# The step of a copy out of PSUM: in the write or in the read

## The chip, the cores and the metric

The kernel runs on the 8 cores of one Trainium2 chip. Each core has its own instruction streams: TensorE (PE, with its weight loads as PEld), VectorE (DVE), ScalarE (ACT), GpSimd (POOL) and SyncE (SP), which here only issues transfers. The metric is the time of the slowest core in microseconds. There is no exchange between cores.

## The reference

One layer of a decoder over a prompt of 2,048 rows (plus 16 meta rows) and, on each core, 128 decode rows, at a model width of 1,024:

```
proj   = xn @ w_in + b_in          # columns: u | glu_a | glu_b | gate_a | gate_b
glu    = glu_a * sigmoid(glu_b)
conv   = silu(layer_norm(depthwise_conv31(glu)))    -> pb = conv @ w_b_out + b
ssm    = S5 scan of u, gelu, GLU                    -> pa = za @ w_a_out
merged = sigmoid(gate_a) * pa + sigmoid(gate_b) * pb
x      = LN1(alpha * x + merged @ w_o + b_o)
x      = LN2(alpha * x + squared_relu_mlp(x))
```

The change touches the evacuation of three of the projections: glu (both halves), gate_a and gate_b.

## The kernel before, in words

Each core holds one sequence: 2,192 tokens in five tiles, t = 0 to 4, of 440 tokens (the last 432, of which 128 are decode rows). Activations lie features on partitions, tokens along the free dimension.

The normalised input XB is kept **by shift**: the tokens whose number leaves the same remainder by 4 lie together, so a tile is four runs of 110 tokens. The products of XB (`dense_xb`, L1167) write their PSUM bank in the same order. Everything behind wants plain order: GL (the GLU's output, stored to DRAM by `glu_store` for the convolution) and the gates in G16. So the copy out of the bank changes the order.

- `in_order(ap)` (L541) is a view of a plain row of tokens as four runs with a step of 4 elements, 8 bytes in bf16.
- `shifts(bank, t)` (L537) is a view of the bank as four runs of neighbours. Between them the first word of a token and the next token's lie 110 words, 440 bytes, apart.

**GLU stage** (the calls G0 to G4). Per tile and chunk k of 8, PE does 16 matmuls into two banks, ga_ and gb_. ACT takes gb_ through a sigmoid into SG, bf16, in the bank's order. DVE's `glu` (L1870) then computes (ga_ + bias) * SG into GL, reading its bank and SG by shift and writing with the step of 4. Between these calls each engine runs other pieces of the program, in an order written out by hand: DVE the statistics, the normalisation and half of the copies of the input's LayerNorm (`entry_stats`, `entry_norm`, `entry_tr`), set-up arithmetic of the SSM (`pre_...`), the copies of `ssm_in` and, in G3, four `run_step` calls of the scan's first tile. After the fourth of these POOL's `scan_carry(0)` can begin. U0, the chunks of u for tiles 0 and 1, comes between G1 and G2; U1, for the others, after G4. There are six banks in rotation. A matmul that takes a bank waits for the evacuation of the product six places before (`bank`, L1094), and that is how a late DVE stops PE.

**Convolution**, 40 chunks, then **gate_b** (GB), 40 chunks: PE does 8 matmuls, ACT one sigmoid from the bank into gb(t). Beside them the convolution's LayerNorm runs: squares on DVE (L1951), sums on PE (L1258, L1259), ACT's square of the mean and root, then DVE's normalisation (L1975, L1976), then ACT's silu. ACT changes its function table between sigmoid, root and silu.

**BO** is the product of the convolution's output, **gate_a** (GA) again 40 chunks with one sigmoid each, then come the SSM's output, two more products, the output projection and the MLP (from about 1,025 us to the end).

Of the kernel before, what the change touches and what calls it, by code (L numbers as in the profile page):

```python
# [9 lines left out]
AF = mybir.ActivationFunctionType  # L10
ALU = mybir.AluOpType
# [129 lines left out]
def view(t, off, dims):  # L141
    full = t[:]
    pstep = full.ap[0][0]
    npart = full.ap[0][1]
    return bass.AP(full.tensor, off, [[pstep, npart]] + [[s, c] for s, c in dims])
# [5 lines left out]
NT_OF = [440, 440, 440, 440, 432]  # L151
# [21 lines left out]
def unit_places():  # L173

    return [(20 * u + 4 * t + o, t, 4 * u + o) for u in range(2) for t in range(NTI) for o in range(4)]
# [140 lines left out]
BANK = {k: i % 6 for i, k in enumerate(BANK_ORDER)}  # L316
# [3 lines left out]
def build():  # L320
# [37 lines left out]
    PE, ACT, DVE, POOL, SP = nc.tensor, nc.scalar, nc.vector, nc.gpsimd, nc.sync  # L358
# [28 lines left out]
    SG = K.sb("SG", [128, 2, NTMAX], BF16)  # L387
# [99 lines left out]
    GL = K.sb("GL", [128, NCH, NTMAX], BF16)  # L487
    U01 = K.sb("U01", [128, 2, 32 * NHMAX], BF16)
    GNEW = K.sb("GNEW", [128, NCH, 128], BF16)
# [15 lines left out]
    PS = PSUM_g.__enter__()  # L505
# [17 lines left out]
    def V(name, k=None):  # L523
        o = VOFF[name]
        if k is None:
            return o
        return VECS[:, o + k:o + k + 1]
# [9 lines left out]
    def shifts(bank, t):  # L537

        return PS[:, bank, 0:NT_OF[t]].rearrange("p (s h) -> p s h", s=4)

    def in_order(ap):  # L541

        return ap.rearrange("p (h s) -> p s h", s=4)

    def xb_piece(kc, c0, rows):
        return view(XB, kc * NTOT + c0 // 4, [(NHTOT, 4), (1, rows // 4)])

    def ga(t):
        return view(G16, 7040 * t, [(NT_OF[t], 8), (1, NT_OF[t])])

    def gb(t):
        return view(G16, 7040 * t + 8 * NT_OF[t], [(NT_OF[t], 8), (1, NT_OF[t])])
# [33 lines left out]
    def new_tokens(t):  # L586

        ns = NSAMP_TOK if t == LAST else 0
        return ns, NT_OF[t] - ns
# [23 lines left out]
    def sig(name, per=8):  # L613
        return Sig(nc, name, per)
# [6 lines left out]
    A_SQE, A_TR, A_U, A_SG, A_SI, A_CV = sig("a_sqe", 1), sig("a_tr", 1), sig("a_u", 32), sig("a_sg"), sig("a_si", 4), sig("a_cv", 40)  # L621
    A_GB, A_GA, A_SO, A_WG = sig("a_gb", 40), sig("a_ga", 40), sig("a_so", 64), sig("a_wg", 40)
# [3 lines left out]
    D_VAR, D_XN, D_TR, D_U, D_GLU, D_SI = sig("d_var", 1), sig("d_xn", 1), sig("d_tr", 1), sig("d_u", 32), sig("d_glu"), sig("d_si", 4)  # L626
# [786 lines left out]
    def act_program():  # L1413
        def act(out, in_, func, bias=None, scale=1.0):
            if bias is None:
                return ACT.activation(out=out, in_=in_, func=func, scale=scale)
            return ACT.activation(out=out, in_=in_, func=func, bias=bias, scale=scale)  # L1417
# [15 lines left out]
        def entry_step(g, k):  # L1433
            if k == ENTRY_SQRT:
                entry_sqrt(g)
            if 0 <= k - ENTRY_TR < len(PIECES[g]):
                entry_tr(PIECES[g][k - ENTRY_TR])
# [7 lines left out]
        def pre_b(stage, k):  # L1445
            if (stage, k) in PRE_B_PAD:
                e8 = PRE_B_PAD[stage, k]
                for ri in range(2):
                    ACT.wait_ge(*(G_PRB, D_PRB)[ri].at(0, e8))
                    if e8 == 0:  # L1450
                        ACT.wait_ge(*G_ZERO.at(0))
                    if e8 >= 2:
                        ACT.wait_ge(*P_PB.at(0, 2 * (e8 - 2) + 1))
                    pads(WPE[:, e8 % 2, ri].rearrange("p q h (g c) -> p h q g c", g=2), TA[:, ri], A_PADB, e8, ri)
            if (stage, k) in PRE_B_PE:
                e8 = PRE_B_PE[stage, k]
                if e8 >= 2:
                    ACT.wait_ge(*AT["wt", e8 - 2])
                for q2 in range(2):
                    b = BANK["pb", 0, 2 * e8 + q2]  # L1460
                    ACT.wait_ge(*P_PB.at(0, 2 * e8 + q2))
                    act(WTE[:, e8 % 2, 2 * q2:2 * q2 + 2, :, :].rearrange("p q k m -> p (q k m)"),
                        PS[:, b, :].bitcast(BF16), AF.Copy).then_inc(*A_PB.inc(0, 2 * e8 + q2))
# [30 lines left out]
        def ssm_in(stage, k):  # L1494
            if (stage, k) not in SSM_IN:
                return
            t, w = SSM_IN[stage, k]
            nk, j = NT_OF[t] // TC, 2 * w
            ACT.wait_ge(*P_SI.at(t, j))
            if t > 0:  # L1500
                ACT.wait_ge(*G_SCAN.at(t - 1))
            elif w == 0:
                ACT.wait_ge(*gz_out.last())
                ACT.wait_ge(*AT["cw", 1])
            act(XH[:, 4 * j:4 * j + 4, :, 0:nk], PS[:, BANK["si", t, j], 0:8 * nk].rearrange("p (q r k) -> p q r k", q=4, r=2),
                AF.Copy).then_inc(*A_SI.inc(t, w))
# [44 lines left out]
        for t in range(NTI):  # L1551
            nt = NT_OF[t]
            for k in range(8):
                ACT.wait_ge(*P_GLU.at(t, k))
                if 8 * t + k >= 2:
                    ACT.wait_ge(*D_GLU.at((8 * t + k - 2) // 8, (k - 2) % 8))
                act(SG[:, k % 2, 0:nt], PS[:, BANK["gb_", t, k], 0:nt], AF.Sigmoid, V("b_in", 16 + k)).then_inc(*A_SG.inc(t, k))
                if t < LAST:
                    entry_step(t + 1, k - LATER[t + 1])
                if t == 0 and k == 0:  # L1560
                    ACT.wait_ge(*D_FR.at(0))
                    act(SINT, FS, AF.Sin, scale=6.283185)
                    act(COST, FCc, AF.Sin, scale=6.283185).then_inc(*A_SIN.inc(0))
                pre_b(f"G{t}", k)
                ssm_in(f"G{t}", k)
            if t == 1:
                for i in range(U_CHUNKS[0]):
                    u_chunk(0, i)
                    pre_b("U0", i)
# [8 lines left out]
        for k in range(40):  # L1578
            c, t = divmod(k, 5)
# [9 lines left out]
        for k, t, oc in unit_places():  # L1589
            ACT.wait_ge(*P_GB.at(0, k))  # L1590
            if k == 0:
                for e in (6, 7):
                    ACT.wait_ge(*AT["cs", e])
                    ACT.wait_ge(*AT["kw", e])
            act(in_order(gb(t)[:, oc, :]), shifts(BANK["gb", 0, k], t), AF.Sigmoid, V("b_in", 32 + oc)).then_inc(*A_GB.inc(0, k))
            conv_ln(k)
            ssm_in("GB", k)
        for k in range(40):
# [1 line left out]
            ssm_in("BO", k)  # L1600
        for k, t, oc in unit_places():
            ACT.wait_ge(*P_GA.at(0, k))
            act(in_order(ga(t)[:, oc, :]), shifts(BANK["ga", 0, k], t), AF.Sigmoid, V("b_in", 24 + oc)).then_inc(*A_GA.inc(0, k))
            ssm_in("GA", k)
        for k in range(64):
            j, tp = divmod(k, 8)
# [42 lines left out]
    def dve_program():  # L1649
        TTm = DVE.tensor_tensor  # L1650

        def dv(ins):
            ins.then_inc(*DS.inc())
            DVE.wait_ge(*DS.last())
# [214 lines left out]

        def glu(t, c):  # L1870
            ns, npr = new_tokens(t)
            a = shifts(BANK["ga_", t, c], t)
            g = SG[:, c % 2, 0:NT_OF[t]].rearrange("p (s h) -> p s h", s=4)
            DVE.wait_ge(*A_SG.at(t, c))
            if t > 0:
                DVE.wait_ge(*AT["gl", t - 1, c])
            if t == LAST:
                DVE.wait_ge(*AT["hist"])
                dv(DVE.scalar_tensor_tensor(out=in_order(GNEW[:, c, :]), in0=a[:, :, 0:32], scalar=V("b_in", 8 + c),
                                            in1=g[:, :, 0:32], op0=ALU.add, op1=ALU.mult))  # L1880
                DVE.tensor_copy(out=GLUS[:, c, :, GOFF:GOFF + TC], in_=GNEW[:, c, :].rearrange("p (s t) -> p s t", t=TC))
            DVE.scalar_tensor_tensor(out=in_order(GL[:, c, 0:npr]), in0=a[:, :, ns // 4:], scalar=V("b_in", 8 + c),  # L1882
                                     in1=g[:, :, ns // 4:], op0=ALU.add, op1=ALU.mult).then_inc(*D_GLU.inc(t, c))

        def ssm_in(stage, k):
            if (stage, k) not in SSM_IN:
# [171 lines left out]
        for k, t, oc in unit_places():  # L2058
# [3 lines left out]
                                     in1=gb(t)[:, oc, :], op0=ALU.add, op1=ALU.mult).then_inc(*D_BO.inc(0, k))  # L2062
# [17 lines left out]
        for k, t, oc in tile_places():  # L2080
            nt = NT_OF[t]
            tmp = (LNA, LNB)[k % 2]
            DVE.wait_ge(*P_AO.at(0, k))
            if k == 0:
# [4 lines left out]
                in0=PS[:, BANK["ao", 0, k], 0:nt].rearrange("p (t k) -> p k t", t=TC),  # L2089
                in1=ga(t)[:, oc, :].rearrange("p (k t) -> p k t", t=TC), op=ALU.mult).then_inc(*D_AO.inc(0, k))  # L2090
# [42 lines left out]
        for kind, i in WO_F1:  # L2133
            if kind == "wo":
                for n, r in enumerate(ROWS_OF[i]):
# [4 lines left out]
                    for h in range(2):  # L2140
                        DVE.wait_ge(*P_WO.at(0, 2 * r + h))
                        DVE.scalar_tensor_tensor(out=half(r, h), in0=half(r, h), scalar=RS[:, 2, r + 1:r + 2],
                                                 in1=PS[:, BANK["wo", 0, 2 * r + h], :], op0=ALU.mult, op1=ALU.add).then_inc(
# [59 lines left out]
    sp_program()  # L2203
    pool_program()
    act_program()
    pe_program()
    dve_program()
# [96 lines left out]
```

## Time and profile before

| what | value |
|---|---|
| median of 3 runs | 1637.32 us (1634.11 to 1776.46) |
| the profiled execution, its own time | 1643.05 us |
| its span on the slowest core (core 5) | 1642.0 us |
| spans of the eight cores | 1618.4 to 1642.0 us |
| PE busy | 1296.5 us (79%) |
| DVE busy | 907.5 us (55%) |
| ACT busy | 514.4 us (31%) |
| POOL busy | 375.3 us (23%) |
| chain that ended last | PE 51%, DVE 22%, DMA 10%, issue 8%, ACT 4%, POOL 3% |

The busy shares are means over stages with very different limits. Each stage has to be read by itself: the stretches, the waits in them and the chain of waits through them. All windows below are microseconds from the first instruction of core 5.

### The profile page before, as it was taken

What the parts mean: (1) busy time and instruction counts of PE and PEld (TensorE: products, weight loads), DVE (VectorE), ACT (ScalarE), POOL (GpSimd) and SP (SyncE); (2) the same over time, 40 slices, a digit from 0 to 9 for tenths busy, and PEclk for the clock granted to TensorE, in tenths of its full rate; (3) what the DMA queues carried; (4) which work ended last, traced back from release to release, by engine and by line L of the source; (5) the groups of instructions that cost most, each with busy time, mean ns of one, the idle gap of its engine ahead of it and who ended that gap; (6) DMA issues with size and microseconds to landing.
All of it is one profiled execution on the core that took longest, in us unless ns stands there. A gap on an engine that the chain in (4) does not pass through costs nothing.

```text
span 1642.0 us, 29309 instructions; the slowest of 8 cores (1618.4 to 1642.0 us)
## 1 busy us (share of the span) xinstructions
PE 1296.5 (79%) x11094; PEld 706.6 (43%) x11094; DVE 907.5 (55%) x1552; ACT 514.4 (31%) x829; POOL 375.3 (23%) x369
## 2 busy tenths in 40 slices
PE   3648778664644677777985999889899999999995
PEld 2326544443332343334454455344544544544442
DVE  5776478247749247865000369886633233234886
ACT  2337432111232567721773420022301401401322
POOL 4314103606501809800810000000000000000434
PEclk8779999788776787989897999999999999999998
DMA  9724541587896462115557523400222112112112
GB/s 179 176 58 131 151 139 41 140 203 194 183 203 165 103 151 39 34 40 125 166 174 203 111 60 133 104 9 19 52 52 44 35 26 52 27 26 52 78 65 77
DMA packets 58822, 164.80 MB, mean 100 GB/s; under 512 B 14623, under 2 KB 31199, under 8 KB 50333
## 3 DMA queue, kind: packets, MB, share of 16 engines
q1 hardware_dynamic: 44461, 102.73, 20.7%
q0 software_dynamic: 6160, 41.44, 14.6%
q10 hardware_dynamic: 8064, 18.77, 5.5%
q8 instruction: 91, 1.49, 0.4%
q14 instruction: 46, 0.38, 0.1%
HBM read 162.56 MB, written 38.72 MB: 123 GB/s over the span
## 4 chain that ended last, share of the span: by engine, by line
PE 51%; DVE 22%; DMA 10%; issue 8%; ACT 4%; POOL 3%; ACTq 1%; DVEq 1%; SPq 0%; POOLq 0%
PE PS L1163 18%; PE PS L1181 16%; PE PS L1172 6%; PE PS L1359 4%; DMA X<-sgsc 2%; PE PS L1195 2%; DMA WSL<-winsc 2%; DMA XJ<-usc 2%; DVE CSE L1849 1%; DVE XH L1657 1%; DMA WA<-winsc 1%; DVE XH L1915 1%; DMA W<-wall 1%; DVE SCR L1912 1%; DVE SCR L1657 1%
## 5 line engine op out<-in xcount | busy, mean ns | idle before, releaser
L1181 PE MATMUL PS<-WSL,H 128*128 128x512 bf16 x1088 | 241.5, 379 | 9.0 <-DVE H L2100 9.0
L1417 ACT ACTIVATE H<-PS,VECS 128x432 bf16<-128x432 f32 (+1 forms) x160 | 98.4, 623 | 311.2 <-PE PS L1163 311.2
L1172 PE MATMUL PS<-XB,WSL 128*128 128x440 bf16 (+1 forms) x800 | 166.1, 366 | 24.5 <-DMA W<-wall 8.2
L973 POOL DMA_DIRECT2D WSL<-wall x26 | 14.6, 560 | 747.3 <-PE PS L1181 312.1
L1181 PEld LDWEIGHTS PS<-WSL,H 128*128 128x128 bf16 x1088 | 106.0, 98 | 138.4 <-issue 11.0
L2174 DVE TENSOR_TENSOR R<-PS,R 128x512 f32<-128x512 f32 x136 | 94.0, 691 | 124.1 <-PE PS L1181 124.1
L2100 DVE TENSOR_TENSOR H<-H 128x432 bf16<-128x432 bf16 (+1 forms) x160 | 69.8, 446 | 127.4 <-ACT H L1417 126.6
L1163 PE MATMUL PS<-X,WSL 128*128 128x432 bf16 (+1 forms) x640 | 122.5, 353 | 5.6 <-DVE X L2156 5.6
L1243 PE MATMUL PS<-X,WSL 128*32 128x440 bf16 (+1 forms) x1280 | 82.2, 407 | 55.5 <-DMA X<-sgsc 33.9
L1172 PEld LDWEIGHTS PS<-XB,WSL 128*128 128x128 bf16 x800 | 79.2, 100 | 104.7 <-issue 41.6
L1163 PE MATMUL PS<-X,WS 128*128 128x432 bf16 (+1 forms) x640 | 119.6, 347 | 0.0
L1172 PE MATMUL PS<-XB,W 128*128 128x440 bf16 (+1 forms) x480 | 105.8, 376 | 9.4 <-DVE GL L1882 9.4
L1417 ACT ACTIVATE G<-PS,VECS 128x440 bf16<-128x440 f32 (+1 forms) x80 | 94.5, 1246 | 27.3 <-PE PS L1172 27.2
L1195 PE MATMUL PS<-XB,WSL 128*32 128x220 bf16 (+1 forms) x2048 | 72.5, 300 | 26.1 <-issue 14.4
L1163 PEld LDWEIGHTS PS<-X,WSL 128*128 128x128 bf16 x640 | 63.1, 99 | 63.4 <-issue 10.1
L1163 PEld LDWEIGHTS PS<-X,WS 128*128 128x128 bf16 x640 | 62.6, 98 | 55.0
L1243 PEld LDWEIGHTS PS<-X,WSL 128*32 128x32 bf16 x1280 | 43.3, 113 | 83.7 <-issue 72.4
L1172 PEld LDWEIGHTS PS<-XB,W 128*128 128x128 bf16 x480 | 49.6, 104 | 59.4 <-issue 24.7
L1163 PE MATMUL PS<-CVN,WSL 128*128 128x440 bf16 (+1 forms) x320 | 63.2, 358 | 13.2 <-ACT CVN L1417 12.0
L1195 PEld LDWEIGHTS PS<-XB,WSL 128*32 128x32 bf16 x2048 | 55.1, 102 | 40.2 <-issue 29.2
L1882 DVE SCALAR_TENSOR_TENSOR GL<-PS,VECS,SG 128x440 bf16<-128x440 f32 (+1 forms) x40 | 45.1, 1136 | 49.4 <-ACT SG L1417 47.5
L1181 PE MATMUL PS<-WSL,MX 128*128 128x512 bf16 x272 | 64.3, 378 | 0.0
(213 smaller groups left out, 2062.7 us busy)
## 6 DMA issues: line engine op xcount, KB each, us to landing
WSL<-wall POOLq DMA_DIRECT2D x26, 1024.0 KB, 11.4
X<-gsc ACTq DMA_DIRECT2D x24, 523.0 KB, 15.2
WSL<-winsc SPq DMA_DIRECT2D x12, 1024.0 KB, 9.5
WA<-winsc SPq DMA_DIRECT2D x8, 1024.0 KB, 6.4
XS<-xp SPq DMA_DIRECT2D x15, 512.0 KB, 9.3
R<-xp SPq DMA_DIRECT2D x15, 512.0 KB, 5.5
yp<-R SPq DMA_DIRECT2D x15, 512.0 KB, 2.7
WS<-wall POOLq DMA_DIRECT2D x5, 1024.0 KB, 9.3
```

The lines of the kernel that those rows point to most:

```text
L1163: ins = MM(PS[:, b, 0:nt], lhsT=wm[:, kc, o4 * 128:(o4 + 1) * 128], rhs=rhs[:, kc, :], start=(kc == 0), stop=(kc == 7))
L1172: ins = MM(shifts(b, t), lhsT=wm[:, kc, o4 * 128:(o4 + 1) * 128], rhs=x[:, kc], start=(kc == 0), stop=(kc == 7))
L1181: ins = MM(PS[:, b, :], lhsT=cols(act, 128 * r, 128)[:, kc, :], rhs=wm[:, kc, :], start=(kc == 0 and bias is None), stop=(kc == 7))
L1195: ins = MM(PS[32 * s:32 * s + 32, b, qq * n:(qq + 1) * n], lhsT=wmat("in", q // 16)[:, kc, 32 * (q % 16):32 * (q % 16) + 32], rhs=view(XB, ...
L1243: ins = MM(PS[op, b, ns:nt], lhsT=lhsT, rhs=xv[:, jj, TOK0[t] + 4 * g:TOK0[t] + 4 * g + npr], start=(g == 0 and t < LAST), stop=(g == 7), ...
L1359: ins = MM(PS[:, b, 0:NT_OF[t]].rearrange("p (t k) -> p t k", t=TC), lhsT=wm[:, kc, 128 * (oc % 4):128 * (oc % 4) + 128], rhs=zt(t)[:, kc] ...
L1417: return ACT.activation(out=out, in_=in_, func=func, bias=bias, scale=scale)
L1657: dv(TTm(out=out, in0=a, in1=b, op=op))
L1849: ins = TTm(out=dst[sl, :, :, gm, :], in0=p0[sl], in1=p1[sl], op=ALU.add if ri == 0 else ALU.subtract)
L1882: DVE.scalar_tensor_tensor(out=in_order(GL[:, c, 0:npr]), in0=a[:, :, ns // 4:], scalar=V("b_in", 8 + c), in1=g[:, :, ns // 4:], op0=ALU.a ...
L2100: TTm(out=h, in0=h, in1=h, op=ALU.mult).then_inc(*D_HD.inc(q, k))
L2174: TTm(out=half(r, h), in0=PS[:, BANK["f2", q, 2 * r + h], :], in1=half(r, h), op=ALU.add).then_inc(*D_F2.inc(q, 2 * r + h))
```

## The change

The two views swap sides. Two helpers are added: `fours(ap)` sees a plain row as groups of four neighbouring tokens, which is contiguous in memory; `bank_tokens(bank, t)` sees the bank in the order of tokens, so that each next element is read 110 words further on and every fourth goes back to a new column.

- The sigmoid of gb_ into SG (L1557) reads with the step and writes SG in plain order. Before, it had no step on either side.
- `glu` reads its bank with the step, reads SG in plain order, and writes GL (and, for the decode rows, GNEW) in plain order.
- The sigmoids of gate_b and gate_a read with the step and write straight on.

Data, counts of instructions, their order on every engine, semaphores and transfers stay as they are. The entry's copies (`xb_piece`) are not touched.

```diff
--- before.py
+++ after.py
@@ -541,6 +541,14 @@
     def in_order(ap):
 
         return ap.rearrange("p (h s) -> p s h", s=4)
+
+    def fours(ap):
+
+        return ap.rearrange("p (h s) -> p h s", s=4)
+
+    def bank_tokens(bank, t):
+
+        return shifts(bank, t).rearrange("p s h -> p h s")
 
     def xb_piece(kc, c0, rows):
         return view(XB, kc * NTOT + c0 // 4, [(NHTOT, 4), (1, rows // 4)])
@@ -1554,7 +1562,7 @@
                 ACT.wait_ge(*P_GLU.at(t, k))
                 if 8 * t + k >= 2:
                     ACT.wait_ge(*D_GLU.at((8 * t + k - 2) // 8, (k - 2) % 8))
-                act(SG[:, k % 2, 0:nt], PS[:, BANK["gb_", t, k], 0:nt], AF.Sigmoid, V("b_in", 16 + k)).then_inc(*A_SG.inc(t, k))
+                act(fours(SG[:, k % 2, 0:nt]), bank_tokens(BANK["gb_", t, k], t), AF.Sigmoid, V("b_in", 16 + k)).then_inc(*A_SG.inc(t, k))
                 if t < LAST:
                     entry_step(t + 1, k - LATER[t + 1])
                 if t == 0 and k == 0:
@@ -1592,7 +1600,7 @@
                 for e in (6, 7):
                     ACT.wait_ge(*AT["cs", e])
                     ACT.wait_ge(*AT["kw", e])
-            act(in_order(gb(t)[:, oc, :]), shifts(BANK["gb", 0, k], t), AF.Sigmoid, V("b_in", 32 + oc)).then_inc(*A_GB.inc(0, k))
+            act(fours(gb(t)[:, oc, :]), bank_tokens(BANK["gb", 0, k], t), AF.Sigmoid, V("b_in", 32 + oc)).then_inc(*A_GB.inc(0, k))
             conv_ln(k)
             ssm_in("GB", k)
         for k in range(40):
@@ -1600,7 +1608,7 @@
             ssm_in("BO", k)
         for k, t, oc in unit_places():
             ACT.wait_ge(*P_GA.at(0, k))
-            act(in_order(ga(t)[:, oc, :]), shifts(BANK["ga", 0, k], t), AF.Sigmoid, V("b_in", 24 + oc)).then_inc(*A_GA.inc(0, k))
+            act(fours(ga(t)[:, oc, :]), bank_tokens(BANK["ga", 0, k], t), AF.Sigmoid, V("b_in", 24 + oc)).then_inc(*A_GA.inc(0, k))
             ssm_in("GA", k)
         for k in range(64):
             j, tp = divmod(k, 8)
@@ -1869,18 +1877,18 @@
 
         def glu(t, c):
             ns, npr = new_tokens(t)
-            a = shifts(BANK["ga_", t, c], t)
-            g = SG[:, c % 2, 0:NT_OF[t]].rearrange("p (s h) -> p s h", s=4)
+            a = bank_tokens(BANK["ga_", t, c], t)
+            g = fours(SG[:, c % 2, 0:NT_OF[t]])
             DVE.wait_ge(*A_SG.at(t, c))
             if t > 0:
                 DVE.wait_ge(*AT["gl", t - 1, c])
             if t == LAST:
                 DVE.wait_ge(*AT["hist"])
-                dv(DVE.scalar_tensor_tensor(out=in_order(GNEW[:, c, :]), in0=a[:, :, 0:32], scalar=V("b_in", 8 + c),
-                                            in1=g[:, :, 0:32], op0=ALU.add, op1=ALU.mult))
+                dv(DVE.scalar_tensor_tensor(out=fours(GNEW[:, c, :]), in0=a[:, 0:32, :], scalar=V("b_in", 8 + c),
+                                            in1=g[:, 0:32, :], op0=ALU.add, op1=ALU.mult))
                 DVE.tensor_copy(out=GLUS[:, c, :, GOFF:GOFF + TC], in_=GNEW[:, c, :].rearrange("p (s t) -> p s t", t=TC))
-            DVE.scalar_tensor_tensor(out=in_order(GL[:, c, 0:npr]), in0=a[:, :, ns // 4:], scalar=V("b_in", 8 + c),
-                                     in1=g[:, :, ns // 4:], op0=ALU.add, op1=ALU.mult).then_inc(*D_GLU.inc(t, c))
+            DVE.scalar_tensor_tensor(out=fours(GL[:, c, 0:npr]), in0=a[:, ns // 4:, :], scalar=V("b_in", 8 + c),
+                                     in1=g[:, ns // 4:, :], op0=ALU.add, op1=ALU.mult).then_inc(*D_GLU.inc(t, c))
 
         def ssm_in(stage, k):
             if (stage, k) not in SSM_IN:
```

## Rows read from the trace of the kernel before

**Rows 1.** Stretches: us; busy us of PE, PEld, DVE, ACT, POOL; clock; DMA share; GB/s.

```profile
30.00:145.00 115.00, 73.99 (x412) 40.46 (x416) 77.05 (x175) 42.20 (x73) 27.66 (x16) 0.79 0.53 129
184.00:271.00 87.00, 71.86 (x543) 40.91 (x542) 63.41 (x90) 27.57 (x52) 0.00 (x0) 0.94 0.33 105
566.00:665.00 99.00, 79.58 (x582) 40.58 (x575) 60.05 (x85) 71.24 (x77) 53.63 (x42) 0.86 0.37 83
783.00:841.00 58.00, 57.53 (x296) 29.13 (x296) 1.76 (x4) 44.69 (x36) 41.43 (x54) 0.95 0.45 140
```

**Rows 2.** Groups of DVE by shape: count | busy us, mean ns | idle before.

```profile
L1882 DVE SCALAR_TENSOR_TENSOR GL<-PS,VECS,SG 128x440 bf16<-128x440 f32 x32 | 37.9, 1197 | 49.4 <-ACT SG L1417 47.5 <-DVE XH L1915 0.7 <-DVE SM L1657 0.4
...
L2061 DVE SCALAR_TENSOR_TENSOR G<-PS,VECS,G 128x440 bf16<-128x440 f32 x32 | 21.5, 673 | 12.9 <-PE PS L1163 12.2 <-DVE XH L1915 0.5 <-DVE PS L1962 0.3
...
L1976 DVE TENSOR_TENSOR LN<-LN,PS 128x440 f32<-128x440 f32 x32 | 19.6, 612 | 3.3
...
L2088 DVE TENSOR_TENSOR LNA<-PS,G 128x440 f32<-128x440 f32 x16 | 9.8, 613 | 1.6 <-PE PS L1163 0.6
```

**Rows 3.** Groups of ACT by shape, the same columns.

```profile
L1417 ACT ACTIVATE G<-PS,VECS 128x440 bf16<-128x440 f32 x64 | 76.6, 1250 | 25.4 <-PE PS L1172 25.3
...
L1417 ACT ACTIVATE XB<-PS,VECS 128x128 bf16<-128x128 f32 x68 | 25.4, 459 | 21.7 <-PE PS L1116 21.7
...
L1417 ACT ACTIVATE SG<-PS,VECS 128x440 bf16<-128x440 f32 x32 | 19.9, 627 | 66.1 <-PE PS L1172 65.1 <-DVE GL L1882 0.9
...
L1417 ACT ACTIVATE X<-PS,VECS 128x128 bf16<-128x128 f32 x4 | 1.5, 461 | 0.0
```

**Rows 4.** PE's waits, 30 to 300 us: total us, times, longest.

```profile
PE PS L1116 <- DVE XS L1686: 31.0, 6, 12.7
PE PS L1172 <- DVE GL L1882: 15.3, 6, 4.4
```

**Rows 5.** Chain that ended last, 30 to 145 us: start, us, what.

```profile
40.69 0.64 ACT SG L1417
41.42 0.06 DVE GL L1882
...
122.93 5.12 PE PS L1172 x16
```

**Rows 6.** The same chain, 184 to 345 us.

```profile
205.24 2.99 PE PS L1172 x16
...
225.60 0.64 ACT SG L1417
...
264.44 1.18 DVE GL L1882
...
271.41 0.74 POOL SCR L979
...
316.04 0.25 POOL HCAR L1021
```

**Rows 7.** The same chain, 340 to 470 us.

```profile
445.62 26.12 DMA X<-sgsc
```

**Rows 8.** ACT in order of time, gate_b's stretch: start, us, what [idle before].

```profile
603.15 1.25 ACT L1417 ACTIVATE G<-PS,VECS 128x440 bf16<-128x440 f32 x1 [1.06 <-PE PS L1172]
604.64 1.24 ACT L1417 ACTIVATE G<-PS,VECS 128x440 bf16<-128x440 f32 x1 [0.23 <-PE PS L1172]
...
615.28 3.23 ACT L1417 ACTIVATE G<-PS,VECS 128x440 bf16<-128x440 f32 x3
618.23 0.64 ACT L1416 ACTIVATE LNA<-PS 128x440 f32<-128x440 f32 x1
```

**Rows 9.** PE in order of time, the same stretch.

```profile
615.89 0.35 PE L1259 MATMUL PS<-G,ONESB 128*128 128x440 bf16 x1
...
636.54 0.53 PE L1258 MATMUL PS<-CVN,ONESB 128*128 128x440 bf16 x1 [4.03 <-DVE G L1951]
```

**Rows 10.** ACT's waits, 783 to 841 us, gate_a's stretch.

```profile
ACT G L1417 <- PE PS L1172: 14.1, 36, 4.4
```

## Prediction

> **What bounds the kernel now.** I read the busy time by stretch first, then the groups by shape, then PE's waits in the GLU stage, then the chain of waits, and last ACT and PE in order of time beside the gates.
>
> PE is busy 74 of 115 us between 30 and 145 us, at a granted clock of 0.79, and DVE 77 [rows 1]. Between 184 and 271 us it is PE 72 and DVE 63 of 87 [rows 1]. Neither is full by its busy share, but PE's waits name DVE: 31.0 us in 6 waits for normalised input, 15.3 us in 6 waits for a GLU result [rows 4]. DVE is a serial list there, so whatever makes one item of it shorter lets all behind it start earlier. The chain shows the same: between 30 and 145 us it passes 12 of the stage's GLU operations and between 184 and 271 us another 10, of the 32 in tiles 0 to 3; the first and the last stand at [rows 5, 6]. A row of 0.06 us there is not a short operation: its successor is held back by it and the rest stands in the chain as "issue".
>
> At 271 us the fourth scan step of DVE lets POOL begin a serial scan that lasts to 316 us [rows 6]. Everything behind hangs on it: u's remainder, DVE's pieces of the convolution kernels, the load of 26 us ahead of the convolution [rows 7]. None of this has a start of its own, so a gain at 271 us should arrive whole at 566 us. Behind it gate_b's stretch has ACT at 71 of 99 us, and gate_a's has PE at 57.5 of 58 us [rows 1].
>
> **The price of the step.** Four rows of DVE with 440 columns [rows 2]:
>
> - GL, bank read in runs, written with a step of 8 bytes: 1,197 ns.
> - The same kind of operation (bank, one pointer scalar, one bf16 tensor, bf16 out) with no step, L2061: 673 ns.
> - A bank read with a step of 55 words, written straight on, L2088: 613 ns; the nearest row without a step, L1976: 612 ns.
>
> So the step in the write costs 1,197 - 673 = 524 ns, and a large step in the read of a bank costs 1 ns. I take 673 ns for the new GL. The bound above is that the step of 110 words is as dear as the written one was, 1,197 ns; below 673 ns no row lies.
>
> The Trainium skill has a measured rule that speaks against this ("Vector Engine (DVE) Microarchitecture Reference", 5.2 Measured stream behaviour on trn2): a source that hops at every element takes 1.73 ns per column where a contiguous one takes 1.054, measured in SBUF. By that rule, as an estimate, GL would be 440 x 0.68 = 0.30 us dearer than 673 ns, and L2088 should show it too. L2088's 613 ns does not [rows 2]; the measurement decides for a bank.
>
> ACT, same width: gates written with the step 1,250 ns, SG without any step 627 ns [rows 3]. ACT has no row with a large step in the read. Its nearest is the entry's copy, which reads its bank with a step of 4 words: 459 ns for 128 columns against 461 ns without [rows 3]. I take 627 ns for gates and SG alike; the ends are 627 and 1,250 ns, and 627 is nearer because both engines' rows with a stepped read show no surcharge.
>
> The Trainium skill ("SBUF — State Buffer", Door 1: the DMA port swizzle) has a rule on the write side too: SBUF has lines of 16 bytes, and two accesses to one line are enough for full rate. Bf16 at a step of 8 bytes makes just two, so by it the step was free and the change would save nothing anywhere. The 1,250 against 627 ns, same function and same width, contradict it [rows 3].
>
> **The change stage by stage.**
>
> 1. *GLU, tiles 0 to 3.* 22 GLU operations on the chain by 0.524 us = 11.5 us. The other 10 lie where DVE idles for ACT (47.5 us before GL) [rows 2]; they only give a longer idle. Where PE's wait becomes shorter than the saving, something else ends it: another copy, a transfer that was 0.5 to 1.6 us behind, ACT's backlog. I allow 1 us for such places and keep 10.5 us. SG changes sides of the step at 0 us.
> 2. *GLU, tile 4.* 8 GL and 8 GNEW get shorter too, but POOL's scan runs from 271 to 316 us over all of it [rows 6]. Cost 0, gain 0. If the scan were shorter, this would be worth some 3 us; it isn't.
> 3. *gate_b.* PE waits 4.03 us and more from 636 us on for DVE's squares [rows 9], and DVE was late because ACT's square of the mean began only at 618.23 us, when its backlog of sigmoids was done, though its sums were in the bank at 615.89 + 0.35 = 616.24 us [rows 8, 9]. The backlog begins with the second of the two sigmoids at 603.15 and 604.64 us, which ends 0.62 us sooner, and four behind the silu block (3.23 us for three of them) shrink by 0.62 us each, until PE's sums bind. Worth 618.23 - 616.24 less the engine's 0.2 to 0.5 us of reaction: 1.5 us. At the other statistics ACT was idle when the sums came. 0.
> 4. *gate_a.* 40 sigmoids by 0.62 us = 25 us of ACT, all beside PE: ACT waited for PE 36 times here already [rows 10]. Gain 0. It costs nothing because PE's matmuls are the cover; if they were half as long, ACT's 1,250 ns would show.
> 5. *The rest* is untouched.
>
> Sum: 10.5 + 1.5 = 12.0 us. The profiled execution had 1643.05 us of its own, 5.7 us above the median shown, and becomes 1631; the median of 1637.3 us becomes **1625.3 us**, 0.7% less. Measurements here tell about 2% from no change, so "faster" and "slower" below mean by over 2%, outside 1604.6 to 1670.1 us.
>
> **Rivals.**
>
> - *Absorbed.* DVE's gain in the GLU stage is taken up by PE, by ACT's sigmoids or by the transfers of the SSM matrices, whose waits were close behind. For it: 47.5 us of DVE's idle before GL is for ACT. Against it: 22 of 32 lie on the chain. Worth -2 to -6 us: 1631 to 1635 us. Chance 0.17.
> - *The step was free.* GL and the gates are slow for another reason than the written step, and keep their price: 1637 us. Against it: gates and SG differ on ACT in nothing but the step, by 623 ns [rows 3]. Chance 0.01. This is what the line rule of the Trainium skill's "SBUF — State Buffer" would give.
> - *Half price.* The read of a bank at 110 words costs half of what the written step did, 0.26 us, on DVE. 22 x 0.26 = 5.8, plus 1.5: about 1630 us. Against it: L2088 [rows 2]. Chance 0.05. The rule of the Trainium skill's "Vector Engine (DVE) Microarchitecture Reference", section 5.2, would give a price near this one.
> - *The clock gives more.* PE's 16 matmuls at 122.93 us, behind waits for DVE, took 5.12 us; the 16 at 205.24 us took 2.99 us [rows 5, 6]. Three such blocks in 30 to 145 us. With shorter waits the clock may hold at its upper level of 2.4 GHz: 3 x 2.1 = 6.4 us on top, 1619 us; twice that with the same in the convolution's stretch, 1612 us. Chance 0.15. Over 33 us less, with gains through all later stages too, 0.04 more.
> - *Slower: the read is as dear as the write was.* ACT and DVE both pay in the read at 110 words what they paid in the write. GL and the gates stay as they are, and SG, which had no step, goes from 627 to 1,250 ns. 10 SG lie on the chain, the first at 40.69 and the last at 225.60 us [rows 5, 6]: 10 x 0.62 = 6.2 us, so 1643.5 us. It decides as soon as GL's new price is over 1,197 - 0.62 x 10/22 = 915 ns together with a dear SG (gate_b left aside). Against it: L2088 on DVE, the entry's copies on ACT. Chance 0.08, and 0.02 more for over 2% slower.
>
> **The numbers.** My forecast of -8 to -16 us has 0.48. Range: down to the clock's case and up over the absorbed one, with the executions' own scatter of some 3 us: 1612 to 1638 us. Left out are the slower rival and the far end of the faster. Faster by over 2%: 0.05; within 2%: 0.92; slower by over 2%: 0.03.
>
> **What the changed profile would show.** GL at 440 columns near 673 ns and the gates near 627 ns with SG unchanged: the price. DVE's fourth scan step, POOL's first scan piece and the convolution's first matmul all some 10 us earlier than 271 us and its successors: step 1 and that it carries. ACT's second square of the mean within 0.5 us of PE's sums: step 3. gate_a still 57 to 58 us long: step 4. The forecast is wrong if SG grows, if PE's waits of rows 4 shrink by less than 8 us, or if the gain at 271 us is lost by 566 us in the transfers.

## The result and the profile after

Four runs of the changed kernel had a median of 1620.71 us (1619.12 to 1623.92), beside 1635.71 us for the kernel before. The ratio is 0.9916, with a 95% interval of 0.9890 to 0.9942: 13.7 us less, between 9.5 and 18.0. The same kernel ran twice more beside the experiments and gave 0.9920 (0.9892 to 0.9949) and 0.9907 (0.9870 to 0.9943). The mean of the three is 0.9914, 14 us less. The forecast was 12.0 us less. By the bound of 2% this is "within 2%", though it is clear of noise.

A few executions are disturbed and some per cent longer, and all ratios leave them out.

DVE's groups by shape in the changed kernel (columns as in [rows 2]):

```profile
L2069 DVE SCALAR_TENSOR_TENSOR G<-PS,VECS,G 128x440 bf16<-128x440 f32 x32 | 21.6, 674 | 13.0 <-PE PS L1171 12.2 <-DVE XH L1923 0.5 <-DVE PS L1970 0.3
L1890 DVE SCALAR_TENSOR_TENSOR GL<-PS,VECS,SG 128x440 bf16<-128x440 f32 x32 | 21.4, 674 | 51.5 <-ACT SG L1425 49.7 <-DVE XH L1923 0.7 <-DVE SM L1665 0.4
...
L1890 DVE SCALAR_TENSOR_TENSOR GL<-PS,VECS,SG 128x304 bf16<-128x304 f32 x8 | 4.2, 526 | 0.0
...
L1887 DVE SCALAR_TENSOR_TENSOR GNEW<-PS,VECS,SG 128x128 bf16<-128x128 f32 x8 | 2.8, 348 | 9.1 <-ACT SG L1425 8.8 <-DVE XH L1923 0.3
```

The new GL takes 674 ns for 440 columns, the same as L2069, which has no step anywhere (L2061 before). It took 1,197 ns [rows 2]. The decode rows' GNEW fell from 501 to 348 ns, which stood so before:

```profile
L1879 DVE SCALAR_TENSOR_TENSOR GNEW<-PS,VECS,SG 128x128 bf16<-128x128 f32 x8 | 4.0, 501 | 6.9 <-ACT SG L1417 6.5 <-DVE XH L1915 0.3
```

A hop of 440 bytes from element to element of a read from the bank (and back at every fourth) costs nothing measurable on DVE.

ACT's groups by shape:

```profile
L1425 ACT ACTIVATE G<-PS,VECS 128x440 bf16<-128x440 f32 x64 | 39.4, 627 | 54.8 <-PE PS L1180 54.6
...
L1425 ACT ACTIVATE SG<-PS,VECS 128x440 bf16<-128x440 f32 x32 | 19.9, 627 | 68.7 <-PE PS L1180 68.2 <-DVE GL L1890 0.4
```

The gates fell from 1,250 to 627 ns and SG stayed at 627 ns, though it now reads with the hop [rows 3]. So the hop in the read of a bank is free on ACT too.

PE's waits between 30 and 300 us, on the slowest core (7):

```profile
PE PS L1124 <- DVE XS L1694: 25.3, 6, 10.8
PE PS L1180 <- DVE GL L1890: 12.1, 5, 5.3
...
PE PS L1180 <- DVE XB L1703: 4.0, 1, 4.0
```

The waits for normalised input were 31.0 us and those for GLU results 15.3 us [rows 4]. Summed over all waits of PE that DVE ends, and taken as a median over the eight cores, they fell from 52.2 to 44.1 us.

The chain of waits on core 7, POOL's first scan piece:

```profile
262.20 0.74 POOL SCR L987
```

On core 5 this stood at 271.41 us before [rows 6]. Over the eight cores its median went from 274.3 to 265.3 us, so **9.0 us of the gain are there at the scan's start** in this profile.

The stretches that answer to [rows 1], shifted to where the stages now lie on core 7 (columns as there):

```profile
30.00:145.00 115.00, 77.69 (x553) 44.56 (x557) 76.81 (x181) 47.26 (x81) 31.69 (x19) 0.81 0.52 135
174.00:262.00 88.00, 73.63 (x548) 42.15 (x542) 57.01 (x90) 28.35 (x54) 0.00 (x0) 0.92 0.36 112
550.00:649.00 99.00, 79.35 (x502) 39.99 (x491) 63.25 (x90) 55.62 (x80) 54.83 (x43) 0.86 0.37 83
764.00:822.00 58.00, 57.40 (x296) 29.10 (x296) 1.88 (x4) 22.54 (x36) 41.49 (x54) 0.95 0.39 128
```

ACT's busy time in gate_b's 99 us went from 71 to 56 us and in gate_a's 58 us from 45 to 23 us. Over all 80 sigmoids it is 80 x 0.62 = 50 us of ACT. PE's busy time in gate_a's stretch is 57.4 of 58 us, as it was. The clock of the first stretch rose from 0.79 to 0.81.

### The profile page after: what moved, and what is told of

Read it like the earlier page. It is cut to its first block, busy times and chain, and to the rows that moved or that the text cites. A ratio compares the mean times of both kernels' runs of the same rounds, so it can differ in the third digit from the quotient of the medians.

```text
span 1622.9 us, 29309 instructions; the slowest of 8 cores (1592.7 to 1622.9 us)
## 1 busy us (share of the span) xinstructions
PE 1294.2 (80%) x11094; PEld 706.4 (44%) x11094; DVE 892.1 (55%) x1552; ACT 469.3 (29%) x829; POOL 376.1 (23%) x369
## 4 chain that ended last, share of the span: by engine, by line
PE 52%; DVE 23%; DMA 9%; issue 8%; ACT 4%; POOL 3%; DVEq 1%; ACTq 0%; SPq 0%; POOLq 0%
PE PS L1171 18%; PE PS L1189 16%; PE PS L1180 8%; PE PS L1367 4%; PE PS L1203 2%; DMA WSL<-winsc 2%; DVE CSE L1857 2%; DMA XJ<-usc 2%; DVE XH L1665 1%; DVE XH L1923 1%; DMA WA<-winsc 1%; DVE SCR L1920 1%; DVE SCR L1665 1%; DMA W<-wall 1%; DVE G L1959 1%
## 5 line engine op out<-in xcount | busy, mean ns | idle before, releaser
L1189 PEld LDWEIGHTS PS<-WSL,H 128*128 128x128 bf16 x1088 | 106.0, 98 | 138.3 <-issue 11.0
L1171 PEld LDWEIGHTS PS<-X,WSL 128*128 128x128 bf16 x640 | 63.1, 99 | 63.6 <-issue 10.5
L1171 PE MATMUL PS<-CVN,WSL 128*128 128x440 bf16 (+1 forms) x320 | 63.3, 358 | 13.3 <-ACT CVN L1425 12.1
L1425 ACT ACTIVATE G<-PS,VECS 128x440 bf16<-128x440 f32 (+1 forms) x80 | 48.7, 626 | 61.6 <-PE PS L1180 61.4
L990 POOL TENSOR_TENSOR XH<-XH,SCR 128x320 f32<-128x320 f32 (+3 forms) x60 | 61.8, 1030 | 8.6
```

Of the source, the lines that this page charges most:

```text
L990: step(POOL.tensor_tensor(out=x, in0=x, in1=m2[:, :, ::-1, :], op=ALU.add))
L1171: ins = MM(PS[:, b, 0:nt], lhsT=wm[:, kc, o4 * 128:(o4 + 1) * 128], rhs=rhs[:, kc, :], start=(kc == 0), stop=(kc == 7))
L1189: ins = MM(PS[:, b, :], lhsT=cols(act, 128 * r, 128)[:, kc, :], rhs=wm[:, kc, :], start=(kc == 0 and bias is None), stop=(kc == 7))
```

## The experiments

Each edit is against the changed kernel or the kernel before, as said. "The scan's start" is POOL's first scan piece, "the stretch to the convolution" runs from the scan's end to PE's first convolution matmul. Both are medians over the eight cores of one profiled execution. The first was 274.3, 274.5 and 274.1 us in three kernels with the old tiles 0 to 3, whose program up to there is the same, but 263.8 to 267.7 us in seven with the new ones, so one profile tells it to about 2 us. The second was 55.8 and 50.6 us in two kernels whose program up to there is the same, so it carries an argument only where several kernels repeat it.

### Tiles 0 to 3 alone

In words of code, on top of the kernel before; the old form is kept for tile 4:

```diff
-            act(SG[:, k % 2, 0:nt], PS[:, BANK["gb_", t, k], 0:nt], AF.Sigmoid, ...)
+            if t < LAST:
+                act(fours(SG[:, k % 2, 0:nt]), bank_tokens(BANK["gb_", t, k], t), AF.Sigmoid, ...)
+            else:
+                act(SG[:, k % 2, 0:nt], PS[:, BANK["gb_", t, k], 0:nt], AF.Sigmoid, ...)
...
+        def glu(t, c):
+            (glu_new if t < LAST else glu_old)(t, c)
```

> The new views for SG and the GLU result in tiles 0 to 3 alone; tile 4 and both gates as before. Theory A (the prediction's steps): this is nearly all of the gain, POOL's first scan piece starts 9 us sooner (median over the cores) and the whole gain of 9 to 11 us arrives at the end; the stretch from the scan's end to the convolution keeps its 56 us. Theory B (part of the gain comes from tile 4, whose earlier end lets the convolution's loads run before the SSM matrix load instead of beside it): 9 us at the scan's start as well, but the stretch from the scan's end to the convolution is 56 us or longer, and the end gains 9 us or less.

Measured: ratio 0.9939 (0.9914 to 0.9963), 10.0 us less. The scan starts at 267.7 us, 6.6 us sooner where both theories had 9. The stretch to the convolution is 53.9 us, where A had 56. The time fits theory A's 9 to 11 us. It doesn't refute B, because the interval reaches from 6 to 14 us.

### Tile 4 alone

The same edit with `t == LAST`.

> The new views for SG and the GLU results in tile 4 alone; tiles 0 to 3 and both gates as before. Theory A: 0 us, POOL's scan from 274 to 319 us covers it all. Theory B: nothing at the scan's start, but the convolution's first loads are issued some 4 us sooner and the stretch from the scan's end to the convolution shrinks by 3 to 7 us, the end by 3 to 7 us.

Measured: ratio 0.9969 (0.9943 to 0.9995), 5.1 us less, with the scan's start at 274.5 us as before. By this, tile 4 is worth something though it lies under the scan. The interval (1 to 9 us) excludes zero by a hair only, so it was asked again from the other side below. The trace does not bear theory B out here: the stretch to the convolution is 52.6 us, between the 50.6 and 55.8 us of kernels with the old tile 4.

### The gates alone

```diff
-            act(in_order(gb(t)[:, oc, :]), shifts(BANK["gb", 0, k], t), AF.Sigmoid, ...)
+            act(fours(gb(t)[:, oc, :]), bank_tokens(BANK["gb", 0, k], t), AF.Sigmoid, ...)
```

and the same for ga(t), on top of the kernel before.

> The new views for both gates alone; SG and GLU as before. Theory A: 1.5 us less, from gate_b, where ACT's second square of the mean follows the sums after 0.15 instead of about 1.9 us. Theory C: the square comes 1.8 us sooner just so, but gate_b's stretch is not shorter, since its end is set by the loads of the SSM matrices and DVE's squares behind them: 0 us. In both gate_a's stretch stays as long as it was.

Measured: ratio 0.9984 (0.9961 to 1.0008), between 6.4 us less and 1.3 us more. ACT's second square of the mean followed the sums after 0.15 us on seven cores and after 1.28 us on one. In the kernel before it took 1.5 to 2.9 us on seven cores and 0.16 on one. gate_b's stretch was not shorter: 105.3 us, against 103.5 before. That is within what this stretch scatters: it was 103.5 to 106.0 us in the four kernels with the old gates (mean 105.1) and 102.8 to 105.3 in eight with the new ones (mean 104.3). The time can't tell 1.5 us from nothing. gate_a's stretch, from its first matmul to the first of the SSM's output, has the same median in both, 68.6 us.

### GL twice in tiles 0 to 3

On top of the changed kernel:

```diff
+            if t < LAST:
+                dv(DVE.scalar_tensor_tensor(out=fours(GL[:, c, 0:npr]), in0=a[:, ns // 4:, :], scalar=V("b_in", 8 + c),
+                                            in1=g[:, ns // 4:, :], op0=ALU.add, op1=ALU.mult))
             DVE.scalar_tensor_tensor(out=fours(GL[:, c, 0:npr]), in0=a[:, ns // 4:, :], scalar=V("b_in", 8 + c),
                                      in1=g[:, ns // 4:, :], op0=ALU.add, op1=ALU.mult).then_inc(*D_GLU.inc(t, c))
```

> The changed kernel with the GL operation of tiles 0 to 3 done twice, so it costs DVE 0.67 us more each time plus one wait for itself of about 0.06 us (0.73 us): the chain's count of 22 of 32, turned round. Theory A: 22 x 0.73 = 16 us slower than the changed kernel, so about 2 us slower than the kernel before, and the scan starts 16 us later than in the changed kernel. If much of the gain was taken up elsewhere and the 9 us at the scan's start come from other things: under 10 us. All 32 on the path would be 23 us.

Its two groups on DVE:

```profile
L1893 DVE SCALAR_TENSOR_TENSOR GL<-PS,VECS,SG 128x440 bf16<-128x440 f32 x32 | 21.6, 676 | 3.3
L1891 DVE SCALAR_TENSOR_TENSOR GL<-PS,VECS,SG 128x440 bf16<-128x440 f32 x32 | 21.6, 674 | 48.2 <-ACT SG L1425 46.7 <-DVE XH L1926 0.7 <-DVE BBI L1811 0.2
```

Measured: ratio 1.0032 (1.0012 to 1.0053), 5.2 us above the kernel before and so about 19 us above the changed one. That is 3 us more than theory A's 16, which the intervals of the two ratios cover. The scan starts at 281.3 us, **16.0 us** later than in the changed kernel (15.7 later than the mean of the seven), which is the 22 x 0.73 us of theory A. The count from the chain holds when the operation gets longer.

### The changed kernel again, and the GLU without the gates

> The changed kernel again, as the yardstick of the next three on one chip. All theories: 0.9916 of the kernel before, within its interval. Its parts alone gave -10.0, -5.1 and -2.6 us, 17.7 us in all. Theory A (the parts add up, the first measurement was 4 us on the low side): about -16 us. Theory B (tile 4's and gate_b's gains are partly the same slack): -13 to -14 us.

Measured: ratio 0.9920 (0.9892 to 0.9949), 13.1 us less.

The second has the changed `glu` and SG, and both gates in their old form.

> SG and the GLU results of all five tiles with the new views, both gates as before. If the gates give 1.5 us or nothing: within 2 us of the changed kernel. If they give the 2.6 us that they gave alone: 2.6 us slower than the changed kernel. The prediction counted the GLU's part at 10.5 us; with tile 4's 5 us that becomes 14 to 15 us less than the kernel before.

Measured: ratio 0.9926 (0.9900 to 0.9952), 12.1 us less, and 1.0 us from the changed kernel on the same chip. The GLU carries nearly all of the gain. The gates' 50 us of ACT give about 1 us, which no run here tells from zero. The parts measured alone sum to 17.7 us (10.0, 5.1, 2.6) against 14 for the whole. With intervals of 4 us each that is no contradiction, and it doesn't decide between adding up and sharing some slack.

### Everything but tile 4

The changed kernel, with the GLU and SG of tile 4 in their old form.

> The changed kernel with tile 4 back in the old views (stepped GL and GNEW, SG in the bank's order); tiles 0 to 3 and the gates stay new. Theory A of the prediction: no slower than the changed kernel, POOL's scan covers tile 4. Theory B (tile 4 opens the way for the decode rows' stores and the convolution's first loads, which then meet the SSM matrix loads less): 3 to 5 us slower, first convolution load closer to the scan's end by 4 us, and the pair of matrix loads on SP taking 2 to 5 us longer than in the changed kernel.

Measured: ratio 0.9945 (0.9923 to 0.9966), 9.0 us less, so 4.1 us slower than the changed kernel beside it. Both directions give tile 4 some 4 to 5 us. The executions of these two kernels alone differ by 4.0 us, with an interval of about 1 to 7. The scan's start is no later than in the changed kernel (263.8 against 265.7 us), but the stretch to the convolution is 52.3 us, where the changed kernel had 48.8, 48.1 and 48.4 us in its three profiles and 48.2 without the new gates.

SP's queue on core 3 of this kernel: start us, us, what (the second row covers two loads of the SSM matrix and the wait between them):

```profile
306.96 0.40 SPq L792 DMA_DIRECT2D X<-gsc  x1
...
320.29 15.28 SPq L740 DMA_DIRECT2D WA<-winsc  x2
```

The same on core 3 of the changed kernel:

```profile
301.78 0.39 SPq L792 DMA_DIRECT2D X<-gsc  x1
...
319.65 12.61 SPq L740 DMA_DIRECT2D WA<-winsc  x2
```

The convolution's first load is issued 5 us sooner there (4 us, counted back from the scan's end), and the pair of matrix loads takes 12.6 us and not 15.3. Over the cores the medians of the pair are 14.9 us without tile 4 and 10.4, 10.5 and 10.8 us in the changed kernel. Roughly, the earlier the convolution's load is issued before the scan's end, the shorter is the pair: medians of 8.0 us ahead and 14.9 us here, 8.4 and 16.4 in the kernel before, 9.7 and 13.6 with the gates alone, 10.7 and 14.7 with tile 4 alone, 11.9 and 12.6 with GL doubled, 13.2 and 10.4 in the changed kernel. What the trace and the program show between them:

1. After tile 4's last GLU PE transposes its decode rows, ACT copies them, and SP, which waits for that copy, issues 17 stores, then a matrix load, then the eight transfers of the convolution's second input piece.
2. When the scan ends, the next matrix load is due, and PE stands still soon without it.
3. If the eight transfers are still under way at that moment, the load shares the DMA engines with them. This is theory B, and the next experiment asks for it.

### The convolution's second input piece moved behind the matrix loads

```diff
-            if i == 3:
+            if i == 15:
                 x4_load(1)
```

Once on the kernel without tile 4, once on the changed kernel.

> The kernel with tile 4 in the old views (as in the run without tile 4), but SP issues the eight transfers of the convolution's second input piece behind the last load of tile 1's SSM matrix, not beside the second. Theory B (tile 4's gain comes from these transfers being out of the matrix load's way): the load issued at the scan's end lands in about 8 us instead of 12, the pair of matrix loads takes 10 us instead of 15, the stretch from the scan's end to the convolution falls from 52 to about 48 us, and the time comes down to the changed kernel's, 4 us less than without the move. Theory A' (tile 4 helps by something else, such as PE or DVE being free sooner): the pair shrinks or not, the stretch stays at 52 us.

Measured: ratio 0.9904 (0.9873 to 0.9936), against 0.9907 for the changed kernel beside it and 0.9945 (0.9923 to 0.9966) for the same kernel without the move. The two differ by 0.0041, with an interval of nearly as much either way. So the 4 us of tile 4 are back without tile 4's new views, by little more than the noise.

The first of the pair of matrix loads is the one due when the scan ends. Without the move it is issued at 320.29 us and stands in the chain of waits on core 3; the second row is the stretch in which it is under way (columns as in [rows 1]; the DMA engines' share is the last but one):

```profile
320.29 12.77 DMA WA<-winsc
320.29:333.06 12.77, 7.02 (x192) 4.85 (x184) 2.67 (x7) 2.21 (x7) 0.00 (x0) 0.98 0.87 265
```

With the move, again on core 3: the pair on SP, the first one's time from issue to landing, the stretch of that, and the chain's row, which is now the second load:

```profile
314.77 8.12 SPq L740 DMA_DIRECT2D WA<-winsc  x2
WA<-winsc SPq DMA_DIRECT2D x1, 1024.0 KB, 4.9
314.77:319.68 4.91, 4.91 (x148) 3.71 (x144) 1.99 (x5) 1.16 (x4) 0.00 (x0) 1.00 0.66 217
322.56 6.78 DMA WA<-winsc
```

The first load takes 4.9 us where it took 12.8 (medians over the cores 5.0 and 12.7), and PE, which was busy for 7.0 of the 12.8 us, no longer waits for it. The second takes about 7 us in both kernels. The pair is at 8.1 us over the cores.

One part of the expectation missed. The stretch to the convolution did not fall to 48 us but rose to 56.2, because the first piece, whose loads lie behind the second's on SP, landed later as well (medians of 55.9 and 49.4 us behind the scan's end). The convolution itself was then shorter by 8.8 us (179.7 against 188.5 us). The gain does not pass through the convolution's start: it shows at POOL's scan of the next tile, which waits for DVE's work behind the matrix loads. On core 3, without the move and with it:

```profile
375.38 0.74 POOL L987 TENSOR_TENSOR SCR<-HCAR,ARP 128x320 f32<-128x320 f32 x1 [59.80 <-DVE XH L1944]
363.06 0.74 POOL L987 TENSOR_TENSOR SCR<-HCAR,ARP 128x320 f32<-128x320 f32 x1 [52.81 <-DVE XH L1944]
```

From the end of the first scan to this one the medians are 60.7 us without the move, 55.1 with it, and 57.4, 56.8 and 56.3 in the changed kernel. From the scan's end to gate_b it is 241.2 us without the move, 236.2 with it, and 238.4, 236.4 and 237.4 in the changed kernel. The kernels with the old tile 4 scatter by 4 to 5 us in both figures, so they go with the argument and do not carry it alone.

> The changed kernel with the same move of the convolution's second input piece. Theory B: its load is already clear of most of the transfers, so 0 to 2 us less than the changed kernel (its stretch of 48 us becomes 46 to 48). If the moved transfers collide with the later loads instead (the convolution's weights and u's stores come there): the convolution starts later and the time is up to 5 us longer.

Measured: ratio 0.9900 (0.9864 to 0.9936), against 0.9907 for the changed kernel beside it: no difference that these runs can tell. So the move gave 4 us beside the old tile 4 and nothing beside the new one. Either way of clearing the load gives the 4 us, and both together give them once, as far as intervals of 5 to 6 us either way show it.

> The changed kernel once more, as the yardstick of the two before it on this chip. All theories: 0.992 of the kernel before.

Measured: ratio 0.9907 (0.9870 to 0.9943).

### The same hop in SBUF

On top of the changed kernel, SG is again written in the bank's order and DVE reads it by tokens:

```diff
-                act(fours(SG[:, k % 2, 0:nt]), bank_tokens(BANK["gb_", t, k], t), AF.Sigmoid, ...)
+                act(SG[:, k % 2, 0:nt], PS[:, BANK["gb_", t, k], 0:nt], AF.Sigmoid, ...)
...
-            g = fours(SG[:, c % 2, 0:NT_OF[t]])
+            g = SG[:, c % 2, 0:NT_OF[t]].rearrange("p (s h) -> p h s", s=4)
```

> The changed kernel with SG still written in the bank's order, so ACT has no step at all, and DVE reads SG in SBUF with a hop of 110 bf16 (220 bytes) at every element beside the hop in the bank; it writes straight on. It asks what the same hop costs when it is in SBUF and not in PSUM. If a hop in SBUF is as free as in the bank: GL 674 ns and the time of the changed kernel. If it costs the 0.68 ns per element that the Trainium skill's page "Vector Engine (DVE) Microarchitecture Reference" gives in 5.2 (an estimate from it): GL 0.97 us, and by the count of 22 on the chain about 6.6 us slower than the changed kernel. If it costs what the written step of 8 bytes did, 1.19 ns: GL 1.2 us and the gain of tiles 0 to 3 gone, 11 us slower.

DVE's groups in this kernel:

```profile
L1890 DVE SCALAR_TENSOR_TENSOR GL<-PS,VECS,SG 128x440 bf16<-128x440 f32 x32 | 30.8, 967 | 49.5 <-ACT SG L1425 47.8 <-DVE XH L1923 0.7 <-DVE SM L1665 0.4
...
L2096 DVE TENSOR_TENSOR LNA<-PS,G 128x440 f32<-128x440 f32 x16 | 9.8, 612 | 1.6 <-PE PS L1171 0.6
```

Measured: GL takes 967 ns, 293 ns or 0.67 ns per element more than with SG in plain order; L2096, the other reader of a bank with a hop (L2088 before), stays at 612 ns. The ratio is 0.9965 (0.9944 to 0.9987), 7.4 us slower than the changed kernel, where 6.6 were expected. The scan starts at 270.4 us, 4.7 us later. The rest is not the chain's: tile 4's GL is longer as well, and the pair of matrix loads takes 13.5 us here. The price of the hop is near the one that the Trainium skill gives ("Vector Engine (DVE) Microarchitecture Reference", 5.2 Measured stream behaviour on trn2), 1.73 against 1.054 ns per column, for 32-bit words in SBUF with one source hopping 4 KiB. For this hop in SBUF the measurement agrees; for the same order read from a bank it found no surcharge.

## Why the prediction was right, and where it was not

**The price of the step: right.** 673 and 627 ns were taken, 674 and 627 measured. Both came from rows of operations with and without the step, the nearest in kind and width. The stepped read on ACT, for which no row with a large step stood, was free as taken. The "half price" and the "slower" rival fall with it, and so does "the step was free". Had the hop been in SBUF, DVE's part of the "half price" (0.26 us) would have come near: it was 0.29 us.

**Step 1, tiles 0 to 3: the size was about 2 us too high.** 10.5 us were expected at the scan's start. Measured were 9.0, 8.6 and 7.8 us in the changed kernel's three profiles, 8.4 without the new gates, 6.6 with tiles 0 to 3 alone, 10.5 with tiles 0 to 3 and the gates, and 9.6 in that kernel with the transfers moved: a mean of 8.6. The step's product missed, and not its count. On all eight cores the chain of the changed kernel still passes 21 GLU operations ahead of the scan's start, where it passed 21 or 22, and 21 x 0.524 would be 11.0 us. The double GL shows the same count from the other side. What is missing is waited for elsewhere: between the first GLU operation and the scan's start, in the medians of the changed kernel's three profiles, PE's rows in the chain are 2.0 to 4.3 us longer and ACT's WPE rows 2.3 to 2.4 us. These are the places for which the prediction allowed 1 us, and they took 2 to 3. No run here takes them apart. So the rival "absorbed" had a real effect and the wrong size: its 1631 to 1635 us did not come.

**That it carries: right.** Tiles 0 to 3 alone gave 10.0 us at the end (6 to 14), and with the gates 9.0 us, no less than the 8.6 us at the scan's start. One item of the path was misplaced: the load of 26 us [rows 7] starts at 445.62 us, inside the convolution, whose first matmul on core 5 is at 371.8 us. It is not ahead of it.

**Step 2, tile 4: wrong.** It was costed at zero, "POOL's scan runs over all of it". Taking tile 4's new views out of the changed kernel cost 4.1 us; put alone on the kernel before they gave 5.1. The step looked at what waits for tile 4's results on the compute engines and not at what its end sets free on SP: 17 stores and eight transfers, which collided with the load that is due when the scan ends. Moving these transfers instead gives the same 4 us, with the first load at 4.9 us instead of 12.8. Had the scan's cover been checked against SP's queue, the rows of SP behind tile 4 would have shown the collision.

**Step 3, gate_b: the mechanism right, the worth open.** The second square of the mean now starts 0.15 us behind the sums. ACT in order of time on core 5, after:

```profile
590.40 1.28 ACT L1425 ACT_TABLE_LOAD   x1
...
592.64 1.15 ACT L1425 ACTIVATE G<-PS,VECS 128x440 bf16<-128x440 f32 x2
594.21 0.63 ACT L1425 ACTIVATE G<-PS,VECS 128x440 bf16<-128x440 f32 x1 [0.42 <-PE PS L1180]
597.24 0.54 ACT L1424 ACTIVATE LNA<-PS 128x440 f32<-128x440 f32 x1 [2.40 <-PE PS L1267]
```

and PE:

```profile
596.74 0.35 PE L1267 MATMUL PS<-G,ONESB 128*128 128x440 bf16 x1
...
615.84 0.35 PE L1266 MATMUL PS<-CVN,ONESB 128*128 128x440 bf16 x1 [2.48 <-DVE G L1959]
```

Before, the four sigmoids behind the silu block ran into 618.23 us, two microseconds past the sums [rows 8, 9]. Now ACT idles 2.40 us before its square, 0.15 us behind the end of the sums at 597.09 us. PE's first wait for DVE's squares, which ends at 636.54 us before [rows 9] and does not start there, fell from 4.03 to 2.48 us, the 1.5 us of the forecast. The stage as a whole can't confirm it: gate_b's stretch is 104.2, 103.9 and 103.9 us in the changed kernel and 103.5 before, and over all kernels the new gates are 0.8 us ahead, less than the scatter. By the time, the gates are worth 1.0 us beside the changed kernel and 2.6 us alone, neither clear of zero.

**Step 4, gate_a: right.** ACT's work halved and the stretch kept its 57 to 58 us of PE. ACT's waits for PE in the 58 us from 764 to 822 us, after:

```profile
ACT G L1425 <- PE PS L1180: 36.1, 36, 4.9
```

They were 14.1 us in 36 waits in the 58 us before [rows 10]. The 22 us more are the 22 us by which ACT's busy time fell: the saving went into idle time.

**The clock's rival** is at most a small part. The granted clock of the first stretch went from 0.78 to 0.81 in the median over the cores; from the first matmul of the SSM's GLU (near 896 us before) to the end nothing changed (738.0 us in both). If the clock gave anything, it is part of the 9 us and no addition that could be told.

So the sum came within 2 us by luck in part: a term of 10.5 us was some 2 us too high, a term of 1.5 us was perhaps 1, and a term of zero was 4 to 5 us, errors of opposite sign. The cases' chances of a change of over 2% add to 0.04 (faster) and 0.02 (slower), where the numbers at the end have 0.05 and 0.03.

## What to carry to other kernels

When a copy out of a bank must change the order, put the hop into the read of the bank and write straight on: on both engines the hop in the bank was free, the written step of 8 bytes made the copy 1.8 times (DVE) and twice (ACT) as long, and the hop in an SBUF read cost DVE 0.67 ns per element. Saved time counts only where the engine's list is what others wait for: 17 us of DVE in tiles 0 to 3 gave some 9 us, 50 us of ACT about 1. "Covered by a long serial piece" has to be checked on the transfer queues too: what the covered work sets free there may meet the one load that is due when the cover ends.

## What the runs showed of the hardware

- DVE and ACT read a bank with a hop of 440 bytes from element to element as fast as one without (674 against 673 ns, 627 against 627 ns for 440 columns). An SBUF operand of bf16 with a hop of 220 bytes made DVE's operation 967 ns.
- A write to SBUF in bf16 with a step of 8 bytes cost 1.19 ns per element more on DVE and 1.42 on ACT. The Trainium skill's line rule ("SBUF — State Buffer", Door 1: the DMA port swizzle), two accesses to a 16-byte line for full rate, would have made it free; for these writes the measurement decides otherwise.
- A load of 1 MB took 12.8 us beside other transfers (265 GB/s and a share of the DMA engines of 0.87 for all together) and 4.9 us nearly alone (217 GB/s, a share of 0.66).
